# Layer norms in steps inside the neighbouring stages, and another order of the MLP's first and last blocks

## The diff under test

A norm is cut into steps for one stretch each: `ln_sums` (ScalarE writes the bf16 copy into `hb` and the squares), `ln` (TensorE's sums, the ones now being 1/1024), `ln_centre` (VectorE's variance, and `h32` less the mean), `ln_root` (ScalarE), `ln_scale` (VectorE) and `ln_out` (ScalarE, from `h32` into `hb`). The steps are placed among the instructions of the stage before and of the stage behind. GpSimd has no part in a norm. Gain and bias reach `h32` by way of the residual: the next stage's first two additions take `ALPHA*gain` as the factor and `ALPHA*bias` as an addend (only the last norm writes `h32` scaled). The MLP's first two and last two blocks take turns over the stretches. The first weights of an MLP and of the GLA stage are loaded ahead of the end of the stage before. The store has four staging tiles instead of two, and VectorE copies most of them. The 32 updates of the SSD sample states, one behind each of MLP 0's units 4 to 35, lie behind units 6 to 33, four of which take two.

```diff
+MLP_ORDER = ([(0, 0), (0, 1), (0, 2), (1, 0), (1, 1), (0, 3), (0, 4), (1, 2), (1, 3), (1, 4)]
+             + [(f, t) for f in range(2, 6) for t in range(5)]
+             + [(6, 0), (6, 1), (6, 2), (7, 0), (7, 1), (6, 3), (7, 2), (6, 4), (7, 3), (7, 4)])
+STATE_AT = sorted([*range(6, 34), 9, 15, 21, 27])
...
+    def act_ln_sums(self, L, t):
+        act.wait_ge(*got(*self.ln_last(L, t)))
+        act.e.copy(out=self.hb[:, :, c0:c0 + w], in_=hv).then_inc(*put("ln_x", L, t))
...
+        act.e.activation(out=self.l_sq[:, :, 0:w], in_=hv, func=AF.Square).then_inc(*put("ln_q", L, t))
+    def pe_ln(self, L, t):
...
+        for c in range(8):
+            pe.e.matmul(p1, lhsT=self.onesb[:, :], rhs=self.hb[:, c, WIDE[t][0]:WIDE[t][0] + w], start=c == 0, stop=c == 7)
+        pe.wait_ge(*got("ln_q", L, t))
+        for c in range(8):
+            i = pe.e.matmul(p2, lhsT=self.onesb[:, :], rhs=self.l_sq[:, c, 0:w], start=c == 0, stop=c == 7)
+    def act_ln_root(self, L, t):
...
+        act.e.activation(out=self.l_tmp[:, 0:w], in_=self.ln_banks(L, t)[0], func=AF.Square).then_inc(*put("ln_t", L, t))
+        act.wait_ge(*got("ln_v", L, t))
+        act.e.activation(out=rs, in_=rs, func=AF.Ln, bias=LN_EPS).then_inc(*act.own())
+        act.wait_ge(*act.prev())
+        act.e.activation(out=rs, in_=rs, func=AF.Exp, scale=-0.5).then_inc(*put("ln_r", L, t))
+    def dve_ln_centre(self, L, t):
...
+        dve.e.tensor_tensor(out=self.l_rs[t % 2][:, 0:w], in0=p2, in1=self.l_tmp[:, 0:w], op=ALU.subtract).then_inc(*put("ln_v", L, t))
+        dve.e.tensor_tensor(out=hv, in0=hv, in1=p1.unsqueeze(1).broadcast_to([128, 8, w]), op=ALU.subtract).then_inc(*put("ln_d", L, t))
+    def dve_ln_scale(self, L, t):
...
+        dve.e.tensor_tensor(out=hv, in0=hv, in1=self.l_rs[t % 2][:, 0:w].unsqueeze(1).broadcast_to([128, 8, w]),
+                            op=ALU.mult).then_inc(*put("ln_z", L, t))
+    def act_ln_out(self, L, t):
...
+            i = act.e.activation(out=hc if L == 3 else self.hb[:, c, c0:c0 + w], in_=hc, func=AF.Identity,
...
# pe_rg, dve_rg; act_rg behind its loop
+            if 42 <= n < 45:
+                self.pe_ln(0, n - 42)
+            if 43 <= n < 46:
+                if n > 43:
+                    self.dve_ln_scale(0, n - 44)
+                self.dve_ln_centre(0, n - 43)
+        self.act_ln_sums(0, 0)
+        self.act_ln_root(0, 0)
+        self.act_ln_sums(0, 1)
...
+        self.act_ln_sums(0, 3)
# pe_mlp
         up(0)
+        self.pe_ln(L, 3)
+        for x in range(40):
+            if x + 1 < 40:
                 up(x + 1)
+            if x == 1:
+                self.pe_ln(L, 4)
+            if x in (35, 36, 38):
+                self.pe_ln(L + 1, {35: 0, 36: 1, 38: 2}[x])
             down(x)
# act_mlp
+        hidden(0)
+        self.act_ln_out(L, 2)
+        self.act_ln_root(L, 3)
+        hidden(1)
+        self.act_ln_sums(L, 4)
+        hidden(2)
+        self.act_ln_root(L, 4)
...
+        self.act_ln_sums(L + 1, 0)
+        hidden(36)
+        self.act_ln_root(L + 1, 0)
+        self.act_ln_sums(L + 1, 1)
+        hidden(37)
...
# dve_mlp
+            if x in (35, 36, 38):
+                self.dve_ln_centre(L + 1, {35: 0, 36: 1, 38: 2}[x])
+            add(x)
+            if x in (35, 36, 38):
+                self.dve_ln_scale(L + 1, {35: 0, 36: 1, 38: 2}[x])
# sp_gla, gp_gla
+        sp.wait_ge(*got("ln_z", 1, 4))
         load(0)
...
+        gp.wait_ge(*got("ml_o", MLP_END[6], 7))
+        load(0)
         gp.wait_ge(*got("ml_o", 39, 7))
-        load(0)
         load_out(0)
# act_gla: ln_sums(1, 3) ahead of its loop, then
+            if n == 0:
+                self.act_ln_root(1, 3)
...
+                    self.act_ln_sums(1, 4)
...
+            if n == 0:
+                self.act_ln_root(1, 4)
+            if n < 3:
+                self.act_ln_out(1, 2 + n)
+            elif n == 58:
+                self.act_ln_sums(2, 0)
+            elif n == 60:
+                self.act_ln_sums(2, 1)
+                self.act_ln_out(2, 0)
+        self.act_ln_root(2, 1)
+        self.act_ln_sums(2, 2)
+        self.act_ln_out(2, 1)
+        self.act_ln_root(2, 2)
+        self.act_ln_sums(2, 3)
# act_store
+        self.act_ln_sums(3, 3)
+        self.act_ln_root(3, 3)
+        self.act_ln_sums(3, 4)
+        self.act_ln_out(3, 2)
+        self.act_ln_root(3, 4)
+        self.act_ln_out(3, 3)
+        self.act_ln_out(3, 4)
+        for k in (13, 15):
+            out(k)
```

More of the change, by code:

```diff
@@ L380, in run_act, with run_pe @@
-    def run_act(self, stop):
+        self.sp_ssd()
+        self.sp_rg()
+        self.sp_states()
+        self.sp_gla()
+        self.sp_store()
+    def run_pe(self):
+        self.pe_load()
+        self.pe_ssd()
+        self.pe_rg()
+        self.pe_mlp(0)
+        self.pe_gla()
+        self.pe_mlp(1)
+        self.pe_store()
+    def run_act(self):
         self.act_setup()
         self.act_load()
[L383 to L398, removed]
@@ L439, in sp_setup, with run_gp @@
+        self.dve_gla()
+        self.dve_mlp(1)
+        self.dve_store()
+    def run_gp(self):
+        self.gp_setup()
+        self.gp_ssd()
+        self.gp_rg()
+        self.gp_mlp(0)
+        self.gp_gla()
+        self.gp_mlp(1)
     def sp_setup(self):
@@ L544, in dve_load, with store_tile, sp_store @@
         self.dve_dt_end()
-    def sp_store(self, stop):
+    def store_tile(self, k):
+        c0, n, kind = TILES[17] if k == 0 else TILES[k]
+        return c0, n, (0 if k == 0 else 1 + (c0 - 144) // 512)
+    def sp_store(self):
         O, sp, got = self.O, self.sp, self.got
[L550 to L570, removed]
@@ L572, in pe_store @@
-    def pe_store(self, stop):
-        pe, got, put = self.pe, self.got, self.put
[L574 to L581, removed]
+        for k in range(17):
+            c0, n, t = self.store_tile(k)
+            dst = O["y_p"][c0 - 144:c0 - 144 + n, :] if k else O["y_s"]
+            sp.wait_ge(*got("st_s", k))
+            sp.e.dma_start(out=dst, in_=self.ystg[k % 4][0:n, :]).then_inc(*self.dmadone("st_y%d" % (k % 4), k))
@@ new lines, in sp_store, with pe_store, turn @@
+        for k in range(13, 17):
+            sp.wait_ge(*got("st_y%d" % (k % 4), k))
+        sp.wait_ge(*got("ssd_do", 1))
+        sp.wait_ge(*got("ssd_dto", 9, 5))
+        for r in range(28, 32):
+            sp.wait_ge(*got("ml_so%d" % (r % 4), r))
+        sp.wait_ge(*got("rg_dc", 7))
+        sp.wait_ge(*got("rg_df", 7))
+        sp.wait_ge(*got("gl_dp", 11))
+        sp.wait_ge(*got("gl_ds0", 10))
+        sp.wait_ge(*got("gl_ds1", 11))
+    def pe_store(self):
+        pe, got, put = self.pe, self.got, self.put
+        def turn(k):
+            c0, n, t = self.store_tile(k)
+            pe.wait_ge(*got("ln_h", 3, t))
+            if k >= 3:
+                pe.wait_ge(*got("st_s", k - 3))
+            else:
+                pe.wait_ge(*got("ml_h", 79, 7))
+                pe.wait_ge(*got("ml_r", 79, 3))
+            pp = self.ps[1 + k % 3]
@@ L582, in pe_store @@
             for c in range(8):
                 i = self.tr(pp[0:n, c * 128:(c + 1) * 128], self.h32[:, c, c0:c0 + n])
[L584 to L594, removed]
+            i.then_inc(*put("st_t", k))
@@ new lines, in pe_store, with store_out, act_store, out @@
+        self.pe_ln(3, 3)
+        for k in range(4):
+            turn(k)
+        self.pe_ln(3, 4)
+        for k in range(4, 17):
+            turn(k)
+    def store_out(self, v, k):
+        n = self.store_tile(k)[1]
+        v.wait_ge(*self.got("st_t", k))
+        if k >= 4:
+            v.wait_ge(*self.got("st_y%d" % (k % 4), k - 4))
+        return self.ystg[k % 4][0:n, :], self.ps[1 + k % 3][0:n, :]
+    def act_store(self):
+        act, put = self.act, self.put
+        def out(k):
+            o, i = self.store_out(act, k)
+            act.e.copy(out=o, in_=i).then_inc(*put("st_s", k))
+        self.act_ln_sums(3, 3)
[7 more added lines that the diff above has]
+            out(k)
@@ L598, in ln_last, with dve_store, out @@
+    def dve_store(self):
+        dve, put = self.dve, self.put
+        def out(k):
+            o, i = self.store_out(dve, k)
+            dve.e.tensor_copy(out=o, in_=i).then_inc(*put("st_s", k))
+        out(0)
+        self.dve_ln_centre(3, 3)
+        out(1)
+        out(2)
+        self.dve_ln_scale(3, 3)
+        out(3)
+        out(4)
+        self.dve_ln_centre(3, 4)
+        self.dve_ln_scale(3, 4)
+        for k in (5, 6, 7, 8, 9, 10, 11, 12, 14, 16):
+            out(k)
     def ln_last(self, L, t):
@@ new lines, in ln_last, with ln_banks, ln_cols @@
+        return ("ml_h", (L // 2) * 40 + MLP_AT[7, t], 7)
+    def ln_banks(self, L, t):
+        a, b = ((3, 2) if t == 3 else (6, 5)) if L == 1 and t >= 3 else (0, 1)
+        w = WIDE[t][1]
+        return self.bank(a)[:, 0:w], self.bank(b)[:, 0:w]
+    def ln_cols(self, L):
+        g = (32 if L % 2 else 0) + 8 * (L // 2)
+        return g, g + 16
+    def act_ln_sums(self, L, t):
```

(202 more changed lines are left out.)

366 lines of the change are left out of this document (128 added, 238 removed).

## The computation

```python
D_MODEL = 1024; DEPTH = 2; ALPHA = (2.0 * DEPTH) ** 0.25; LN_EPS = 1e-5; D_FF = 4 * D_MODEL
def _layer_norm(x, g, b):
    mu = jnp.mean(x, -1, keepdims=True)
    var = jnp.mean(jnp.square(x - mu), -1, keepdims=True)
    return (x - mu) * lax.rsqrt(var + LN_EPS) * g + b
def _sq_relu_mlp(h, w1, w2):
    return jnp.square(jax.nn.relu(h @ w1)) @ w2
for layer in range(DEPTH):     # layer 0: SSD heads and RG-LRU blocks; layer 1: GLA and HGRN2 heads
    mixed, states = (_even_mixer if layer % 2 == 0 else _odd_mixer)(h, ...)
    h = _layer_norm(ALPHA * h + mixed, ln1_g[layer], ln1_b[layer])
    h = _layer_norm(ALPHA * h + _sq_relu_mlp(h, mlp_w1[layer], mlp_w2[layer]), ln2_g[layer], ln2_b[layer])
```

## The kernel as it stood

| what | before |
|---|---|
| median of 3 runs | 3930.56 us (3844.56 to 3968.72) |
| profiled execution | 3842.3 us |
| its span, slowest core (eight cores: 3816.7 to 3840.7) | 3840.7 us |
| TensorE / VectorE / ScalarE / GpSimd busy | 2747.7 / 1961.3 / 1447.8 / 1630.1 us |
| share of the chain that ended last | PE 47%, DVE 14%, POOL 13%, issue 12%, ACT 10%, DMA 3% |
| inside MLP 1, 3400 to 3600 us: TensorE busy | 197.94 of 200 us, granted clock 1.00 |
| the same: VectorE / ScalarE / GpSimd busy | 81.34 / 35.69 / 65.97 us |

### One profiled run, no edit

One profiled execution on the slowest core, in us unless ns is written; L12 is line 12 of the kernel. 1 busy time (PEld: TensorE's weight loads), 2 busy tenths in 40 slices (PEclk: granted clock), 3 DMA queues, 4 the chain that ended last, 5 costly groups with the idle time before them and its releaser, 6 DMA issues.

```text
span 3840.7 us, 49748 instructions; the slowest of 8 cores (3816.7 to 3840.7 us)
## 1 busy us (share of the span) xinstructions
PE 2747.7 (72%) x15392; PEld 1436.6 (37%) x15647; DVE 1961.3 (51%) x3085; ACT 1447.8 (38%) x2759; POOL 1630.1 (42%) x1588
## 2 busy tenths in 40 slices
PE   3676667644655499998188888677867654999982
PEld 3333333322222244443044444444444422444432
DVE  4477567655557344445445555454535463434441
ACT  3454454344243211112344443545454442111124
POOL 1233433344334544433644344455454556333344
PEclk8687788877878699998599989887778776999996
DMA  7100410212100334430332212222232102222102
GB/s 146 19 2 9 41 17 1 28 14 25 14 2 9 44 58 86 81 68 9 44 67 39 48 52 52 34 40 36 41 42 40 34 1 44 30 37 45 23 1 93
DMA packets 223289, 145.81 MB, mean 38 GB/s; under 512 B 107108, under 2 KB 202152, under 8 KB 223032
## 3 DMA queue, kind: packets, MB, share of 16 engines
q0 software_dynamic: 141008, 70.97, 16.0%
q1 hardware_dynamic: 82024, 71.63, 6.6%
HBM read 177.30 MB, written 36.24 MB: 56 GB/s over the span
## 4 chain that ended last, share of the span: by engine, by line
PE 47%; DVE 14%; POOL 13%; issue 12%; ACT 10%; DMA 3%; DVEq 0%; POOLq 0%; ACTq 0%; SPq 0%
PE ps L154 25%; POOL arenaF L162 3%; PE ps L2615 3%; PE ps L2750 3%; DVE arenaF L1787 2%; DVE arenaF L2247 2%; POOL arenaB L2505 2%; PE ps L2144 2%; PE ps L1357 2%; PE ps L2113 2%; POOL h L162 1%; PE ps L1523 1%; PE ps L2638 1%; PE ps L2730 1%; DMA arenaF<-xp 1%
## 5 line engine op out<-in xcount | busy, mean ns | idle before, releaser
L162 DVE TENSOR_TENSOR h<-h,ps 128x512 f32<-128x512 f32 (+1 forms) x560 | 337.2, 611 | 483.1 <-PE ps L154 480.4
L154 PE MATMUL ps<-hb,wbuf 128*128 128x512 bf16 (+1 forms) x2512 | 492.8, 351 | 100.2 <-DMA wbuf<-w 95.0
L154 PE MATMUL ps<-arenaB,wbuf 128*128 128x512 bf16 (+1 forms) x2512 | 482.7, 348 | 2.7 <-DVE h L162 0.2
L158 ACT ACTIVATE arenaF<-ps 128x512 f32<-128x512 f32 (+1 forms) x340 | 181.6, 534 | 785.3 <-PE ps L154 668.3
L162 POOL TENSOR_TENSOR arenaB<-arenaF 128x512 bf16<-128x512 f32 (+1 forms) x320 | 290.6, 916 | 429.1 <-ACT arenaF L158 417.4
L154 PEld LDWEIGHTS ps<-hb,wbuf 128*128 128x128 bf16 x2560 | 236.1, 99 | 345.8 <-issue 108.1
L154 PEld LDWEIGHTS ps<-arenaB,wbuf 128*128 128x128 bf16 x2560 | 233.0, 98 | 243.0 <-issue 0.3
L2750 PE MATMUL ps<-arenaB,wbuf 128*128 128x512 bf16 (+1 forms) x597 | 168.8, 398 | 49.1 <-DVE arenaB L3096 23.8
L3116 DVE TENSOR_TENSOR h<-h,ps 128x512 f32<-128x512 f32 (+2 forms) x245 | 157.8, 673 | 87.5 <-PE ps L2750 83.9
L154 PE MATMUL ps<-arenaB,onesb 128*128 128x512 bf16 (+1 forms) x314 | 92.5, 464 | 150.4 <-DVE arenaB L678 150.0
L162 POOL TENSOR_TENSOR arenaF<-arenaF 128x512 f32<-128x512 f32 (+1 forms) x40 | 125.6, 3139 | 160.7 <-ACT arenaF L158 160.7
(11 more groups left out here) (317 smaller groups left out, 5689.3 us busy)
## 6 DMA issues: line engine op xcount, KB each, us to landing
wbuf<-w POOLq DMA_DIRECT2D x32, 1024.0 KB, 15.1
wbuf<-w_in_o POOLq DMA_DIRECT2D x40, 256.0 KB, 8.2
wbuf<-w_in_e POOLq DMA_DIRECT2D x36, 256.0 KB, 5.9
arenaF<-xp SPq DMA_DIRECT2D x16, 512.0 KB, 6.8
arenaF<-st_ssd SPq DMA_DIRECT2D x32, 256.0 KB, 4.2
ssd_s<-arenaF SPq DMA_DIRECT2D x32, 256.0 KB, 3.2
arenaF<-st_gla SPq DMA_DIRECT2D x4, 2048.0 KB, 10.4
gla_s<-arenaF SPq DMA_DIRECT2D x4, 2048.0 KB, 13.1
```

Of the source, the lines that this page charges most:

```text
L154: return pe.e.matmul(out, lhsT=lhsT, rhs=rhs, start=start, stop=stop)
L158: return a.e.activation(out=out, in_=in_, func=func, **kw)
L162: return v.e.tensor_tensor(out=out, in0=a, in1=b, op=op)
```

## Timing with the edit

Change in run time: -6.2%.

| | before | changed |
|---|---|---|
| executions compared | 3838.35 and 3844.56 us | 3599.83, 3600.03 and 3610.37 us |
| ratio of the two, 95% interval | | 0.938, 0.9339 to 0.9422 |
| core 7: span | 3832.8 us | 3593.1 us |
| core 7: PE / DVE / ACT / POOL busy | 2759.6 / 1961.5 / 1447.9 / 1629.9 us | 2770.5 / 1926.9 / 1493.9 / 1346.8 us |

In the profiled execution of the changed kernel one die ran at a lower granted clock (0.83 against 0.87), so its rows are read from core 7 of the other die; disturbed executions are left out of the ratio. Core 7 of the kernel before serves as the counterpart in time.

A forecast was written before the change was run, and what follows sets the result against it. TensorE bounds the MLPs, while GpSimd is busiest in the norms. Of 444 us of norms and store, 180 stay open and 25 are added elsewhere: about 240 us off 3841, so 3600 us, range 3530 to 3690.

The forecast's parts named there:

- The total: Whole kernel: 3600 us, range 3530 to 3690, about 240 us less than the span of 3841; chance 0.94 faster by over 2%.
- hiding the norm behind the neighbouring stages' matmuls: MLPs: ScalarE and VectorE are under half busy, so most of the norm's work, some 14 us ScalarE per 512-token stretch, hides.
- GpSimd leaving the norm: Four norms: GpSimd is the busiest engine, for example 81.08 of 103 us, and the change takes it out; no separate gain given.
- What stays open: Norms and end: time still not hidden, 25 us at the first norm, 50 second, 45 third, 60 end; 180 of 444.
- the lengthening beside the gaps: MLPs and projections: about 15 us of column sums on TensorE and another 10 from VectorE's long passes, 25 in all.
- column sums: Inside the MLPs and projections: the norm's sums now run there and add about 15 us to TensorE.
- VectorE's long passes: VectorE's passes hold up the adds that free PSUM, adding another 10 us.
- 444 us of norms and store: Four norms and the store: stretches where nothing but the norm runs and TensorE is little busy add up to 444 us.
- some 25 us queued before the MLP's first ReLU: Third norm: ScalarE has some 25 us queued before the MLP's first ReLU, the reason given for 45 us staying open.
- GpSimd's weight loads: Norms: GpSimd's weight loads no longer queue behind the norm; no size given.
- The strongest way to miss: MLP blocks and mixers' ends: in-order ScalarE and VectorE queues stall TensorE as long as the gaps; near 3800 us, within 2% (0.04).

## Afterwards

### Why the prediction was right, and where its terms were not

**The total** was foretold as 3600 us, 240 less than before; measured were 3600 and 0.938 of the time before. The direction and the size were right. The way there was right in its place (the gain lies in the four norms and nowhere else) and wrong in two of its terms and in the weight of its reasons; that the sum still met 3600 us is in part luck, as two errors in it nearly cancel.

**The main cause.** The prediction put the gain down to hiding the norm behind the neighbouring stages' matmuls. More than half of it comes without any hiding, by something that it had seen and not priced: GpSimd leaving the norm. The kernel before with only that done (ScalarE squares the mean, VectorE subtracts it, everything else as it was) took 3707 to 3713 us, where the kernel before took 3836 to 3843 beside it: some 130 us of the 240. In the old norm GpSimd and VectorE held each other up: VectorE's cast of 128x4096 took 10.91 us beside GpSimd's subtraction and 2.29 without it, GpSimd's 128x512 multiplication 5.51 us beside VectorE's scaling and 1.03 alone, and in the third norm a stretch of 512 tokens came every 20.7 us in the mean, in place of 12.6 with GpSimd out. The page "SBUF — State Buffer" of the Trainium skill, section "Who interferes with whom", says that VectorE and GpSimd share one pair of ports as an exclusive lock, which the instruction that starts first holds to its end; on VectorE's side this holds for a cast in a two-port mode, and for an instruction with two inputs in SBUF beside a GpSimd instruction that reads SBUF. The trace agrees: the late one ended 1.1 us (GpSimd) and 2.2 us (VectorE) after the early one, about its own length alone.

**Hiding** is worth 86 us: the changed kernel with its norm's steps put back into blocks between the stages took 3686 us. The prediction's sum was one of hiding and put no part of the 240 down to anything else.

**What stays open, said to be 180 us,** was too much; **the lengthening beside the gaps, said to be 25 us** (15 for the column sums on TensorE, 10 for VectorE's long passes), was too little. The prediction had counted 444 us of norms and store in the kernel before. Take as a gap the time from a mixer's last scan, or an MLP's last down projection, to the first work of the stage behind it (or the end). On core 7 the four gaps, 573 us with the stages' own run-out and start in them, shrank by 370, which would leave 74 of the 444; and the two ends of both MLPs with the first GLA units grew by 115 us, from 581 to 695. These two errors nearly cancel: 205 us were foretold as the remainder, 189 were left by this count.

Of the 115 us, 37 are the column sums, said to be 15: TensorE spent 37.5 us on them in these five stretches, and none before. Another 62 are idle time of TensorE, 80 us in place of 18; what makes the last 15, busy time beyond the sums, stays open. In the first ten and the last ten units of the two MLPs it waited 20.0 us for VectorE's additions, where the prediction had 10, and 38.5 us for ScalarE's ReLU, for which the prediction had nothing outside the gaps. These waits come of the queue order, as those in the first ten units of MLP 1 (core 7 of the changed kernel) show:

```profile
PE ps L162 <- ACT arenaF L844: 21.6, 4, 16.6
PE ps L162 <- DVE h L885: 3.5, 2, 3.2
```

Of the 33 us that these ten units grew, 25 are waits, 21.6 of them for ScalarE's ReLU (the line named). The timelines of TensorE and ScalarE on the same core say why:

```profile
3004.55 1.16 PE L162 MATMUL ps<-hb,wbuf 128*128 128x144 bf16 x16
3022.31 2.08 PE L162 MATMUL ps<-hb,wbuf 128*128 128x144 bf16 x16 [16.59 <-ACT arenaF L844]
```

```profile
3006.49 5.76 ACT L714 ACTIVATE hb<-h,pcol_s 128x512 bf16<-128x512 f32 x8 [7.19 <-DVE h L704]
3012.15 0.57 ACT L678 ACTIVATE arenaF<-ps 128x512 f32<-128x512 f32 x1
3013.62 0.63 ACT L680 ACTIVATE arenaF<-arenaF 128x512 f32<-128x512 f32 x1 [0.89 <-DVE arenaF L693]
3014.34 0.63 ACT L682 ACTIVATE arenaF<-arenaF 128x512 f32<-128x512 f32 x1
3014.88 3.59 ACT L633 CAST hb<-h 128x4096 bf16<-128x4096 f32 x1
3018.37 3.61 ACT L640 ACTIVATE arenaF<-h 128x4096 bf16<-128x4096 f32 x1
3021.89 0.45 ACT L844 ACTIVATE arenaF<-ps 128x144 f32<-128x144 f32 x2
```

The MLP's first matmuls began at 3004.55, and their ReLU at 3021.89 stands behind a scaling, a root, a copy and a square. The prediction had named this queue ("some 25 us queued before the MLP's first ReLU") but placed it in the gap; TensorE, which had started, stood still for 16.6 us of it. With the norm's steps back in blocks it still waited 15.5 us there: this wait is not the price of placing the steps inside the MLP, but of the ReLU standing behind the norm's last steps in ScalarE's queue.

**GpSimd's weight loads** no longer queue behind the norm, as the prediction said without a price. Done alone on the kernel before, early loads gave about 28 us (3810 to 3812 against 3835 to 3841, and 3873 once), though the trace had put 44 to 47 us in each of three norms (core 5) down to waits for weights. At the first norm TensorE then waited 37.9 us for ScalarE and VectorE in place of the 43.9 for the weights: the transfer had only come last.

**The other order of the MLP's blocks,** which the prediction gave no price either, is worth nothing that can be measured: with the plain order and the norm's steps still inside the stages the kernel took 3589 to 3593 us, against 3600 to 3610.

**The strongest way to miss,** stalls in the in-order queues as long as the gaps, came true for about a sixth of what the gaps gave: 62 us of idle time against 370. With the column sums and the rest of the lengthening it is a third, 115 us.

What was not tried: the changed kernel with GpSimd's steps put back, which would say what GpSimd costs a norm that is hidden. That the parts roughly add up (130 for GpSimd's steps, 28 for the loads, against 152 for the block form; then 86 for placing) is how far the split is shown.

### What to carry to other kernels

Before a phase is hidden behind its neighbours, look at what paces it: two rows of the same operation and shape with durations five times apart, each inside another engine's long instruction, point to contention, and taking one engine out can give more than the overlap. Overlap is not paid for only by the engine that was idle: the queues that carry the hidden work delay the small operations on which the matmuls wait, and the norm's own matmuls move in beside the neighbours' as well, so count the lengthening of the neighbours as a term of its own. A wait that the trace puts down to a transfer is worth only what the transfer ends later than everything else; here some 28 us of 135 on core 5.

### What the runs showed of the hardware

GpSimd and VectorE made each other slow: VectorE's casts of 128x4096 from f32 to bf16 took 2.29 or 10.91 us in one norm. GpSimd's 128x512 multiplication took 1.03, 3.09 or 5.51 us, by where VectorE stood. VectorE's subtraction of a mean held in PSUM took 4.41 us for 128x4096, as long as the scaling by a factor held in SBUF (4.42). TensorE's granted clock over the four stretches around the norms was 0.80 to 0.85 before and 0.90 to 0.94 after, where the same work took 255 us less; its busy time there was 756 and 753 us.
